# Scores of blocks 2 and 3 issued sooner in attention; the gating unit's mixing done per pair of tiles

### What is the reference?

```python
h = rms_norm(x, norm1_g)
q, k, v, z, ga, gg = split(h @ w_in)
a = sliding_window_sink_attention(rope(q), rope(k), v, sinks) @ w_attn_branch   # blocks of 128, window 128, 8 heads
# chunked_spatial_gating(gelu(z)):
u, v = z[..., :512], z[..., 512:]
v = layer_norm(v, ln_g, ln_b).reshape(b, nc, 128, 8, 64)       # nc = 8 chunks, 8 channel groups of 64
w = w_s * tril                                                 # (8, 128, 128), one matrix for each group
mixed = einsum("gqp,bcpgd->bcqgd", w, v) + b_s
g = (u * mixed) @ w_gmlp_branch
x = x + (sigmoid(ga) * a + sigmoid(gg) * g) @ w_out
x = x + hierarchical_moe(rms_norm(x, norm2_g)); return rms_norm(x, final_norm_g)
```

### What was edited?

The scores of blocks 2 and 3 and their maxima move ahead in each attention tile, and slab 9 is split in the last attention tile. In the first gate stage the mixing matmuls read the values of two tiles at once (128 columns in place of 64) and stand behind the branch's product of the pair's second tile. The gelus of the two halves of z are apart, and the layer norm of a pair's first tile stands behind the gate's eviction of that tile on VectorE.

```diff
-        p6 = ps("p6", [P, HALF])
-        p7 = ps("p7", [P, HALF])
+        p67 = ps("p67", [P, 2, HALF])
+        p6, p7 = p67[:, 0, :], p67[:, 1, :]
+        def v_of_pair(g):
+            v = c_z[1][:, GW + g * 64:GW + g * 64 + 64]
+            return bass.AP(v.tensor, v.offset, [v.ap[0], [5120, 2], [1, 64]])
+        mix_of = p67[:, :, :].rearrange("p a (g u d) -> p u (a g) d", u=2, d=64)
...
-            return {(0, 0): [6], (0, 1): [7], (TILES // 2 - 1, 0): [8]}.get(...)
+            return {(0, 0): [6], (0, 1): [7], (TILES // 2 - 1, 0): [8], (TILES // 2 - 1, 1): [9]}.get(...)
... SyncE, first gate stage
-                        wait(sp, g_done, t + 1)
-                        sp.dma_start(g_d[rows(t), :], c_g[:, u, :]).then_inc(g_out[u], 16)
-                        if ahead(t):
-                            load_z(t + 2, u, pair + 1)
+                    if gmlp and u == 1:
+                        if not last:
+                            wait(sp, mix_done, pair + 1)
+                            for n in range(2):
+                                load_z(2 * pair + n + 2, n, pair + 1, ("v",))
+                        for n in range(2):
+                            wait(sp, g_done, 2 * pair + n + 1)
+                            sp.dma_start(g_d[rows(2 * pair + n), :], c_g[:, n, :]).then_inc(g_out[n], 16)
+                            if not last:
+                                load_z(2 * pair + n + 2, n, pair + 1, ("u",))
... ScalarE, first gate stage
-                if gmlp:
-                    gelu(0, 0, 0)
-                    if gmlp and first:
-                        split_hi(act, 9)
-                    if gmlp and not last:
-                        gelu(t + 1, 1 - u, pair + u)
+                    if gmlp:
+                        for n in range(2):
+                            (gelu_u if u else gelu_v)(n, pair)
... VectorE, stage_b
                 maxima(1)
                 for n in slabs_of_b(pair, u):
                     split_lo(dve, n)
+                maxima(2)
                 keep_pT(0)
-                maxima(2)
+                maxima(3)
                 keep_pT(1)
                 stage_half(t_next, half_no(1, t + 1, 0), 0)
-                maxima(3)
... VectorE, first gate stage
-                    ln_stats(0, 0)
-                    ln_apply(0, 0)
-                    if gmlp and first:
-                        split_lo(dve, 9)
+                    if gmlp and u == 1:
+                        ln_apply(t, 1)
                     ... stage_half of both halves of the next tile
-                        wait(dve, mix_done, t + 1)      # + bs, then * u, for this tile
-                    if gmlp and not last:
-                        ln_stats(t + 1, 1 - u)
-                        ln_apply(t + 1, 1 - u)
                     ... the gate's eviction: (tanh + 1) * pA
+                    if gmlp and u == 0:
+                        ln_stats(t, 0)
+                        dve.drain()
+                        ln_stats(t + 1, 1)
+                        ln_apply(t, 0)
+                    if gmlp and u == 1:
+                        wait(dve, mix_done, pair + 1)   # + bs for both tiles, then * u for both
... TensorE, stage_b
                 z_part(2)
+                scores(2)
                 z_part(3)
                 turn_p(0)
-                scores(2)
+                scores(3)
                 z_part(4)
                 turn_p(1)
                 values(0)
-                scores(3)
... TensorE, first gate stage
-                    if gmlp:                             # ahead of the branch's product
-                        wait(pe, ln_done, t + 1)
-                        wait(pe, g_done, t)
-                        for g in range(GROUPS):
-                            lo = g * (GW // GROUPS)
-                            last_ = T.matmul(p6[:, lo:lo + 64], wsT[:, g, :], c_z[u][:, GW + lo:GW + lo + 64], start=True, stop=True)
-                        last_.then_inc(mix_done, 1)
                     ... the branch's product
+                    if gmlp and u == 1:
+                        wait(pe, ln_done, t + 1)
+                        wait(pe, g_done, t - 1)
+                        for g in range(GROUPS):
+                            at = g % 4 * 128
+                            last_ = T.matmul((p6, p7)[g // 4][:, at:at + 128], wsT[:, g, :], v_of_pair(g), start=True, stop=True)
+                        last_.then_inc(mix_done, 1)
```

More of the change, by code:

```diff
@@ L346, in build @@
         src_in = [sem("src_in0"), sem("src_in1")]
-        z_in = [sem("z_in0"), sem("z_in1")]
+        zv_in = [sem("zv_in0"), sem("zv_in1")]
+        zu_in = [sem("zu_in0"), sem("zu_in1")]
+        gelu_u_done = sem("gelu_u_done")
         am_in = [sem("am_in0"), sem("am_in1")]
@@ L450, in slabs_of_b @@
         def slabs_of_b(pair, u):
-            return {(0, 0): [6], (0, 1): [7], (TILES // 2 - 1, 0): [8]}.get((pair, u), []) if type(pair) is int else []
+            return {(0, 0): [6], (0, 1): [7], (TILES // 2 - 1, 0): [8], (TILES // 2 - 1, 1): [9]}.get((pair, u), []) if type(pair) is int else []
         block = ctx.enter_context(nc.Block())
@@ L526, in load_src, with load_z @@
                 sp.dma_start(c_src[u], (g_d if c_stage >= 2 else ao_d)[rows(t), :]).then_inc(src_in[u], 16)
-            def load_z(t, u, pair):
+            def load_z(t, u, pair, parts=("v", "u")):
                 wait(sp, z_out[u], 16 * pair + 16)
-                sp.dma_start(c_z[u], z_d[rows(t), :]).then_inc(z_in[u], 16)
+                if "v" in parts:
+                    sp.dma_start(c_z[u][:, GW:2 * GW], z_d[rows(t), GW:2 * GW]).then_inc(zv_in[u], 16)
+                if "u" in parts:
+                    sp.dma_start(c_z[u][:, 0:GW], z_d[rows(t), 0:GW]).then_inc(zu_in[u], 16)
             def load_sum(c_stage, t, u, pair):
@@ L597, in _ @@
                 n0 = (SLAB_C1, SLAB_E0, SLAB_E1, SLAB_O)[c_stage] + 3
-                over_tiles(sp, stage_c, [lambda: load_slabs(12)] if gmlp else [],
-                           before_last=lambda: load_slabs(n0, n0 + 1))
+                if gmlp:
+                    for t in range(TILES):
+                        if t == TILES - 2:
+                            load_slabs(n0, n0 + 1)
+                        stage_c(t // 2, t % 2, t == 0, t == TILES - 1)
+                        if t == 0:
+                            load_slabs(12)
+                else:
+                    over_tiles(sp, stage_c, before_last=lambda: load_slabs(n0, n0 + 1))
                 load_slabs(n0 + 2)
@@ L941, in _, with gelu_v, gelu_u @@
                 half_stage = 2 + c_stage
-                def gelu(t, u, pair):
-                    wait(act, z_in[u], 16 * pair + 16)
-                    nc.scalar.activation(c_z[u], c_z[u], ACT.Gelu_apprx_tanh).then_inc(gelu_done, 1)
-                if gmlp:
-                    gelu(0, 0, 0)
+                def gelu_v(u, pair):
+                    wait(act, zv_in[u], 16 * pair + 16)
+                    nc.scalar.activation(c_z[u][:, GW:2 * GW], c_z[u][:, GW:2 * GW], ACT.Gelu_apprx_tanh).then_inc(gelu_done, 1)
+                def gelu_u(u, pair):
+                    wait(act, zu_in[u], 16 * pair + 16)
+                    nc.scalar.activation(c_z[u][:, 0:GW], c_z[u][:, 0:GW], ACT.Gelu_apprx_tanh).then_inc(gelu_u_done, 1)
                 def stage_c(pair, u, first, last):
@@ L1258, in stage_c @@
                         stage_half(0 if last else t + 1, half_no(half_stage, t + 1, 1), 1)
-                    if gmlp:
-                        wait(dve, mix_done, t + 1)
[L1262 to L1270, removed]
-                    if gmlp and not last:
-                        ln_stats(t + 1, 1 - u)
-                        ln_apply(t + 1, 1 - u)
                     wait(dve, tile_done, base + t + 1)
@@ L1282, in stage_c @@
                     gated.then_inc(dve_evac, 1)
+                    if gmlp and u == 0:
[5 more added lines that the diff above has]
+                        wait(dve, mix_done, pair + 1)
+                        if type(pair) is int and pair == 0:
+                            dve.wait_ge(z_out[0], 64)
+                            dve.wait_ge(z_out[1], 64)
+                        for n in range(2):
+                            wait(dve, g_out[n], 16 * pair)
+                            V.tensor_tensor(c_g[:, n, :].rearrange("p (g d) -> p g d", g=GROUPS), mix_of[:, 1 - n, :, :],
+                                            bs[:].unsqueeze(2).broadcast_to([P, GROUPS, GW // GROUPS]), ALU.add)
+                        dve.drain()
+                        for n in range(2):
+                            wait(dve, gelu_u_done, 2 * pair + n + 1)
+                            V.tensor_tensor(c_g[:, n, :], c_g[:, n, :], c_z[n][:, 0:GW], ALU.mult).then_inc(g_done, 1)
                 n0 = (SLAB_C0, SLAB_C1, SLAB_E0, SLAB_E1)[c_stage] + 3
```

### What does the profiler show before the change?

The page is one execution under the profiler, slowest core; times in us unless marked ns, Lnnn a source line. Parts: engine busy times, 40 slices in busy tenths (PEclk is TensorE's granted clock), DMA queues, the critical chain, the costliest instruction groups (busy, mean ns, idle before and its releaser), DMA issues.

```text
span 1341.6 us, 17927 instructions
## 1 busy us (share of the span) xinstructions
PE 1243.6 (93%) x6063; PEld 1016.9 (76%) x6065; DVE 888.3 (66%) x1018; ACT 707.1 (53%) x818; POOL 197.0 (15%) x242
## 2 busy tenths in 40 slices
PE   6999999999999999999968999999999999999990
PEld 5876787788887878788846888887777877787770
DVE  5446556586434444365545999888888888888863
ACT  4434333443323322242325877777777777777843
POOL 3200000000110001012240121111111111111114
PEclk9999999999999999999978999999999999999995
DMA  9260113265636464636355999999999999999947
GB/s 323 84 208 36 72 45 112 83 237 182 224 100 210 157 220 125 235 134 244 117 220 199 362 362 388 375 362 354 368 372 365 362 356 365 358 363 361 368 135 260
DMA packets 85360, 328.78 MB, mean 245 GB/s; under 512 B 13466, under 2 KB 14650, under 8 KB 60705
## 3 DMA queue, kind: packets, MB, share of 16 engines
q1 hardware_dynamic: 69536, 299.47, 60.3%
q0 software_dynamic: 15456, 28.21, 8.3%
q10 hardware_dynamic: 288, 0.07, 0.0%
HBM read 286.52 MB, written 57.95 MB: 257 GB/s over the span
## 4 chain that ended last, share of the span: by engine, by line
PE 43%; issue 2%; DMA 2%; DVEq 1%; POOL 1%; ACT 1%; DVE 1%; POOLq 0%; SPq 0%; ACTq 0%
PE pA L446 13%; PE pA L448 13%; PE pA L447 13%; PE pX L1764 2%; PE p L1779 1%; DMA acc_d<-xgt 1%; DMA raw<-acc_d 1%; DVEq L1303 0%; POOL hrstd L695 0%; DMA xgt<-h_d,xgt 0%; PE p L1705 0%; DVEq L1314 0%; DMA table_d<-xgt 0%; PE p L1697 0%; DVE xgt L1375 0%
## 5 line engine op out<-in xcount | busy, mean ns | idle before, releaser
L446 PE MATMUL pA<-whi,sth 128*128 128x512 f32 (+1 forms) x1152 | 467.4, 406 | 34.9 <-issue 25.3
L448 PE MATMUL pA<-whi,stl 128*128 128x512 f32 (+1 forms) x1152 | 446.3, 387 | 0.0
L447 PE MATMUL pA<-wlo,sth 128*128 128x512 f32 (+1 forms) x1152 | 444.2, 386 | 0.0
L434 DVE TENSOR_TENSOR wlo<-raw,whi 128x2048 fp32r<-128x2048 f32 x120 | 273.6, 2288 | 41.9 <-ACT whi L427 31.2
L446 PEld LDWEIGHTS pA<-whi,sth 128*128 128x128 f32 x1152 | 218.6, 190 | 89.6 <-issue 47.5
L427 ACT ACTIVATE whi<-raw 128x2048 fp32r<-128x2048 f32 x120 | 229.1, 1916 | 48.9 <-DMA raw<-in_expert_w_down_dram 30.3
L447 PEld LDWEIGHTS pA<-wlo,sth 128*128 128x128 f32 x1152 | 218.7, 190 | 44.4 <-issue 5.7
L448 PEld LDWEIGHTS pA<-whi,stl 128*128 128x128 f32 x1152 | 217.8, 189 | 45.5
L434 DVE TENSOR_TENSOR wlo<-arena,whi 128x2048 fp32r<-128x2048 f32 x95 | 217.0, 2289 | 52.4 <-ACT whi L427 49.4
L427 ACT ACTIVATE whi<-arena 128x2048 fp32r<-128x2048 f32 x95 | 182.4, 1922 | 64.3 <-DMA arena<-in_expert_w_up_dram 47.0
L860 ACT ACTIVATE sth<-xgt 128x512 fp32r<-128x512 f32 (+1 forms) x96 | 60.2, 630 | 175.0 <-PE pA L448 151.9
(11 more groups left out here) (199 smaller groups left out, 1213.4 us busy)
## 6 DMA issues: line engine op xcount, KB each, us to landing
arena<-in_expert_w_gate_dram SPq DMA_DIRECT2D x62, 1024.0 KB, 14.1
raw<-in_expert_w_down_dram SPq DMA_DIRECT2D x62, 1024.0 KB, 14.3
raw<-in_expert_w_up_dram SPq DMA_DIRECT2D x33, 1024.0 KB, 13.9
arena<-in_expert_w_up_dram SPq DMA_DIRECT2D x31, 1024.0 KB, 14.3
raw<-in_w_in_dram SPq DMA_DIRECT2D x15, 1024.0 KB, 9.0
arena<-in_x_dram SPq DMA_DIRECT2D x8, 512.0 KB, 4.2
z_d<-arena SPq DMA_DIRECT2D x8, 512.0 KB, 2.7
arena<-z_d SPq DMA_DIRECT2D x8, 512.0 KB, 3.7
```

The costliest lines, as they stand in the source:

```text
L434: nc.vector.tensor_sub(wlo[:, base % SPLIT_SLOTS, :], raw_slots[slot], whi[:, base % SPLIT_SLOTS, :].bitcast(F32)).then_inc(lo_conv, 1)
L446: nc.tensor.matmul(out_ap, hi[:, k, :], wh, start=first, stop=False)
L447: nc.tensor.matmul(out_ap, hi[:, k, :], wl, start=False, stop=False)
L448: return nc.tensor.matmul(out_ap, lo[:, k, :], wh, start=False, stop=last)
```

### What were the times without the change?

| | before |
|---|---|
| median of 3 runs | 1341.56 us (1340.74 to 1343.69) |
| the profiled execution | 1343.52 us, span 1341.6 us |
| TensorE busy | 1243.6 us (93%) |
| VectorE busy | 888.3 us (66%) |
| ScalarE busy | 707.1 us (53%) |
| mean granted clock of TensorE | 0.98 |

### What did the forecast say?

TensorE, busy nearly without a gap, was taken to bound both stages. The terms -6.8 - 0.9 + 2.0 + 3.0 + 0.3 sum to -2.4 us, giving 1339.2 us, between 1335.8 and 1342.8 us.

### Did it help?

Change in run time: +0.74%.

| | before | after |
|---|---|---|
| median | 1341.56 us (7 runs, 1339.31 to 1343.69) | 1352.68 us (7 runs, 1348.3 to 1354.61) |
| ratio | | 1.0074, 95% interval 1.006 to 1.0088 |
| the profiled execution | 1343.52 us, span 1341.6 us | 1354.61 us, span 1352.8 us |
| TensorE busy | 1243.6 us (93%) | 1245.6 us (92%) |
| mean granted clock | 0.98 | 0.972 |

The kernel is slower by 11.1 us by the medians, 9.9 us by the ratio. Of the 11.2 us between the two profiled spans, 6.6 us lie in the attention stage and 2.1 us in the first gate stage; the start is 1.6 us shorter, and all that follows (350.01 to 1341.6 us before, 357.13 to 1352.8 us after) is 4.1 us longer.

What follows compares the result with a forecast made beforehand.

Steps and rivals of the forecast that it cites:

- one wait of 2 us in place of two, so nothing gained: Attention tiles that split a slab: waits of 1.03 and 0.61 us, about 2 us with tails, become one; no change.
- Tile 7 carries slab 9: +2.0 us: Attention stage: tile 7 now splits slab 9 and so gets a wait of 2 us, +2.0 us.
- Mixing, 6.8 us saved: First gate stage: 128 columns cost no more than 64, so a pair takes 1.7 us, not 3.4; four pairs.
- The first gate tile no longer waits for slab 9: Start of the first gate stage: the wait for the split of slab 9 goes, -0.9 us.
- Gate stage, first pair: +3.0 us: Tile 1's transposed source, behind other VectorE work, takes 7.7 us from about 1 us in; TensorE wants it after 6.
- The 0.3 us for slabs 11 and 12: First gate stage: the splits of slabs 11 and 12 may add 0.3 us.
- Elsewhere VectorE keeps up: Gate stage, beyond the first pair and the splits of slabs 11 and 12: VectorE adds no further wait.
- The strongest way to the other side: Late norm also holds up mixing in every pair, 1.5 us or more each: 1344.5 us; slower by over 0.2% given 0.12.

Runs made afterwards that it cites:

- the gate part alone: The changed kernel with the attention stage's order of before on TensorE and VectorE, slab 9 still split in attention tile 7: 1344.3 us, ratio 1.0025.
- the attention part alone: The kernel of before with only the attention stage's new order on TensorE and VectorE, slab 9 still split in the gate stage: 1345.19 us, ratio 1.0029.

### Why was the prediction wrong?

The forecast was a gain of 2.4 us, 1339.2 us, and the kernel lost 11.1 us, 1352.68 us against 1341.56 us.

**The main cause is in the attention stage.** On VectorE the change puts the maxima of block 2 (1.6 us) ahead of the copy of block 0's turned probabilities. In three of the four tiles that also split a weight slab (2.29 us) TensorE then stands still for 1.8 us in one piece, and in the profiled execution its granted clock fell to 1.2 GHz behind all three; in the fourth it waits 1.34 us and the clock stayed up. The kernel of before had a fall in no tile. Of the 11.2 us between the two profiled spans 6.6 us lie in this stage. With the copies alone put back ahead of the maxima the kernel took 1341.92 us against 1352.68 us, which is as much as the whole loss. The attention stage went from 179.1 us to 168.7 us, where it had been 172.5 us before the change; so 3.8 us of what came back are a gain over before, and they cover a loss in the gate stage that stayed. With nine bf16 matmuls that nobody reads put into the wait, and the wait no shorter, the stage lost its three falls and 4.4 us in its profile; the times alone (1348.99 us) are not clearly apart from the changed kernel's.

**The step that failed: "one wait of 2 us in place of two, so nothing gained".** The length was right, 1.76 to 1.80 us of idle time against 1.03 and 0.61 us in two pieces before. What was left out, a term of nothing in the sum, is the clock: two pieces of 1.0 and 0.6 us left it at 1.00 in every such tile of before, one of 1.8 us was followed by a fall in three of three tiles here. Each fall takes about 1.5 us (4.4 us for three), nearly the wait's own length again. The Trainium skill, page "TensorE: Matmul & The Clock Gate", section "Part 1: The HAM clock gate", has the two levels of 1.2 and 2.4 GHz and says that the moment at which steady matmuls reach the upper one shifts from run to run. The profiled executions show such a chance for the falls: with the attention order alone, the same three waits were followed by one fall and not three.

**"Tile 7 carries slab 9: +2.0 us"** was the right sign and too large: 1.2 us with the attention order of before.

**"Mixing, 6.8 us saved"** was right. A middle pair of tiles takes 19.1 us where two tiles took 20.9 us, 1.8 us for each of four pairs; an instruction of 128 columns takes 0.11 us (1.78 us for sixteen), as one of 64 did (1.70 us).

**"The first gate tile no longer waits for slab 9"** was right: the wait of 0.68 us is gone.

**"Gate stage, first pair: +3.0 us"** was right in mechanism and near in size: TensorE waits 2.71 us, or 2.9 us counted at the spacing of 0.23 us from its last instruction before (283.74 us) to 286.84 us. The forecast's own terms, 7.7 us from about 1 us into the tile against 6 us, come to 2.7 us and not 3.0, and the pieces that it named, with the source's own pass, to 7.1 us of the 7.7. The fall of the clock behind this wait, seen in the changed kernel and not with the gate part alone, was not in the sum. The 0.3 us for slabs 11 and 12 did not appear.

**The second step that failed: "Elsewhere VectorE keeps up".** It does, but tile 7's source waits for a transfer. In both kernels SyncE issues the loads of two weight slabs (2 MB) ahead of the stores of tile 6's source, and ScalarE may not overwrite that source's buffer until the stores have landed. The store of the low half held it until 9.1 us after its issue in both (334.37 to 343.44 us before, 339.38 to 348.51 us changed), and from the start of the stage that end is the same, 79.2 us. Before, this held ScalarE for 7.20 us and cost TensorE nothing but 0.26 us at most, as it reached the product that needs tile 7's source only at 82.3 us of the stage, with that tile's mixing (1.7 us) just ahead. With the mixing out of the way and slab 9's wait gone TensorE would reach it at 76.5 us, so the slack is used up. The forecast counted the time that TensorE saves up to that point, but read only the slack of the engines and not that of the queue. Cost: 4.16 us of waiting and a clock at 0.50 behind it. With the loads issued behind tile 6's transfers that wait was 0.37 us, the gate stage took 82.3 us in place of 87.8 us, and the kernel 1346.69 us. The Trainium skill, page "DMA: Bandwidth & Descriptors", section "Queues, rings and completion order", says that each DMA engine takes the descriptors of a ring in their order; the traces agree, with 9.1 us for this 256 KB store behind the loads in both kernels.

**The strongest way to the other side** was named as the late norm holding up the mixing in every pair. No pair showed it: the mixing waited 0.26 us at most. Its figure of 1344.5 us does not follow from its terms either, as four pairs of 1.5 us on top of the forecast give 1345.2 us. The loss came another way.

With both undone, the copies ahead of the maxima and the loads behind tile 6's transfers, the kernel took 1339.01 us, a ratio of 0.9979 (0.9968 to 0.9989) to before. That is the gain that the change had in it. It is close to the 1339.2 us forecast by luck, as it comes by another sum: 3.8 us from attention, which had been forecast as none, and 3.5 us from the gate stage in the traces, less about 4 us that the timed runs give back, at a mean clock of 0.977 against 0.981. What stays open is where they do, and how much of the changed kernel's 11.1 us is of this kind: the two stages show 8.7 us, and the two falls in the expert stage of its profile need not be in every run. The expert stage is one place to look, though the change does not touch it: between 735 and 1300 us the profile of before has no idle time of TensorE above 1.54 us, the changed kernel and its variants have two to four of 1.61 to 2.21 us each, for a reason that no run shows. Nor is it shown why the attention part alone (1345.19 us) and the gate part alone (1344.3 us) sum to less than the two together.

### What carries over to other kernels?

On an engine with a clock that answers to idleness, keep the waits apart: before two short waits become one long one, read the granted clock behind every wait of the trace that is as long or longer. One such wait does not settle it. In the trace of before the clock fell with waits of 2.47 us (they ended at 708.99 and 724.96 us) and stayed up behind one of 1.98 us (to 1302.86 us), so 1.8 us would have looked safe; such a fall belongs in the sum, with a chance. When VectorE serves TensorE in turns, order its work by what TensorE asks for next (the copy that the next matmul reads) and put work for later (the next maxima) behind it, above all where a long piece such as a weight split stands ahead. And when an engine is to reach some work sooner, follow the DMA queue as one more engine: a small store that stands behind a bulk load, and whose buffer the next tile needs, may have landed just in time only because the engine came late.

### What did the runs show of the hardware?

- A fall of the clock is not certain for a given wait. Behind idle times of 1.75 to 1.80 us in attention tiles 0, 1 and 6 it came three times of three in the changed kernel, once of three with the attention part alone, twice of three with the slab loads issued behind tile 6's transfers. Behind 2.70 us in the first gate pair it stayed away with the gate part alone and came in the other five profiles. Behind 2.21 and 1.94 us in the changed kernel's expert stage it came, behind 1.77 and 1.65 us there it stayed away, and so it did in most other such cases: of all 24 idle times of 1.61 to 2.21 us between 735 and 1300 us in the seven profiles of the changed kernel and its variants, four were followed by a fall. In the gate part alone four of 1.82 to 2.13 us had none. So the length of the idle time alone does not decide it, and one execution's profile over- or understates such a cost, and the spread of the runs grows: 1339.31 to 1343.69 us before, 1348.3 to 1354.61 us after.
- A plain fp32 matmul instruction of 64 columns costs what one of 128 costs, 1.70 us against 1.78 us for sixteen, each with its own load of 128x128 fp32 weights.
- Nine bf16 matmuls in a wait of 1.8 us, which nobody reads, were enough to hold the clock in three of three waits of one profile, and cost nothing where TensorE waits anyway: `values` starts 13.8 us behind the first matmul of the stage in tile 0 with them, and 13.9 us without.
